# Second pass of an expert layer: rows of expert_v placed by the load of eight partitions

**Profile.** The page is one execution under the profiler, slowest core; times in us unless marked ns, Lnnn a source line. Parts: engine busy times, 40 slices in busy tenths (PEclk is TensorE's granted clock), DMA queues, the critical chain, the costliest instruction groups (busy, mean ns, idle before and its releaser), DMA issues.

```text
span 712.1 us, 8796 instructions; the slowest of 8 cores (698.4 to 712.1 us)
## 1 busy us (share of the span) xinstructions
PE 598.7 (84%) x3012; PEld 410.7 (58%) x3012; DVE 591.1 (83%) x880; ACT 452.0 (63%) x629; POOL 121.3 (17%) x95
## 2 busy tenths in 40 slices
PE   2799899999888989999888998998759789892555
PEld 1667688778656756679764455443336774392320
DVE  3899798898998999889769888888789898689800
ACT  2777977686868888978778777787646841041000
POOL 1000000010010000000010000000074584488610
PEclk9999999999999999999879888999979658787697
DMA  8999999999999999999999999999999999899992
GB/s 256 338 312 341 344 338 343 328 340 344 340 341 327 322 345 343 344 331 338 339 336 348 328 338 341 341 344 331 335 336 344 342 315 334 291 331 338 340 319 110
DMA packets 34220, 233.10 MB, mean 327 GB/s; under 512 B 5650, under 2 KB 5666, under 8 KB 5866
## 3 DMA queue, kind: packets, MB, share of 16 engines
q1 hardware_dynamic: 24048, 174.34, 72.4%
q0 software_dynamic: 9968, 58.13, 24.3%
q10 hardware_dynamic: 160, 0.07, 0.1%
HBM read 245.97 MB, written 0.26 MB: 346 GB/s over the span
## 4 chain that ended last, share of the span: by engine, by line
PE 37%; DMA 25%; DVE 24%; issue 6%; ACT 6%; DVEq 0%; POOLq 0%; SPq 0%; POOL 0%; ACTq 0%
DMA raw<-in_units 14%; DVE wlo L1371 10%; PE PS L880 6%; DMA raw<-in_expert_u,eidx 5%; PE PS L881 5%; PE PS L890 4%; DMA gx<-in_expert_v,vidx 4%; PE PS L891 4%; ACT whi L536 3%; PE PS L935 3%; PE PS L1294 2%; PE PS L875 2%; DVE raw L1731 2%; PE PS L877 2%; PE PS L876 2%
## 5 line engine op out<-in xcount | busy, mean ns | idle before, releaser
L1371 DVE TENSOR_TENSOR wlo<-raw,whi 128x1024 fp32r<-128x1024 f32 x328 | 389.7, 1234 | 38.6 <-ACT whi L536 18.5
L536 ACT ACTIVATE whi<-raw 128x1024 fp32r<-128x1024 f32 x328 | 333.8, 1053 | 100.4 <-DMA raw<-in_units 30.5
L880 PE MATMUL PS<-whi,xt 128*128 128x512 f32 x288 | 122.2, 424 | 10.8 <-DVE wlo L1371 10.4
L881 PE MATMUL PS<-wlo,xt 128*128 128x512 f32 x288 | 115.9, 403 | 0.0
L880 PEld LDWEIGHTS PS<-whi,xt 128*128 128x128 f32 x288 | 55.6, 193 | 31.3 <-DVE wlo L1371 13.9
L881 PEld LDWEIGHTS PS<-wlo,xt 128*128 128x128 f32 x288 | 55.7, 193 | 9.3
L890 PE MATMUL PS<-whi,heads_t 128*64 128x512 f32 x128 | 58.7, 458 | 2.8 <-DVE wlo L1371 2.7
L891 PE MATMUL PS<-wlo,heads_t 128*64 128x512 f32 x128 | 54.9, 429 | 0.0
L935 PE MATMUL PS<-const,ev 64*128 64x32 f32 (+2 forms) x272 | 36.8, 279 | 14.6 <-ACT ev L631 10.6
L935 PEld LDWEIGHTS PS<-const,ev 128*128 128x128 f32 (+1 forms) x272 | 35.0, 196 | 24.1 <-ACT ev L631 14.1
L1731 DVE SCALAR_TENSOR_TENSOR raw<-raw,xw 128x2048 f32<-128x2048 f32 x16 | 36.3, 2286 | 6.5 <-DMA raw<-in_expert_u,eidx 6.4
(11 more groups left out here) (386 smaller groups left out, 932.8 us busy)
## 6 DMA issues: line engine op xcount, KB each, us to landing
raw<-in_units SPq DMA_DIRECT2D x164, 1024.0 KB, 12.5
xs<-in_x_seq SPq DMA_DIRECT2D x2, 1024.0 KB, 9.2
raw<-in_expert_u,eidx POOLq DMA_INDIRECT x17, 21.3
x<-in_x_own POOLq DMA_DIRECT2D x1, 256.0 KB, 8.1
out<-ev SPq DMA_DIRECT2D x1, 256.0 KB, 2.1
raw<-in_expert_v,vidx POOLq DMA_INDIRECT x14, 14.7
gx<-in_expert_u,eidx POOLq DMA_INDIRECT x9, 16.5
gx<-in_expert_v,vidx POOLq DMA_INDIRECT x9, 24.1
```

Of the source, the lines that this page charges most:

```text
L536: act.activation(whi[:, u % HI, :], raw[:, n % RAW, (u % 2) * HW:(u % 2 + 1) * HW], ACT.Copy).then_inc(hi_made, 1)
L880: pe.matmul(PS[:, b % 2, :], x, vh, start=first, stop=False)
L881: mm = pe.matmul(PS[:, b % 2, :], x, vl, start=False, stop=last)
L1371: dve.tensor_tensor(wlo[:, u % LO, :], raw[:, n % RAW, (u % 2) * HW:(u % 2 + 1) * HW], whi[:, u % HI, :].bitcast(F32), ALU.subtract).then_ ...
```

**Old kernel.**

| what | value |
|---|---|
| median of three runs | 715.5 us (713.17 to 721.95) |
| the profiled execution's own time | 713.88 us |
| its span, slowest core (core 7) | 712.1 us |
| spans of cores 0 to 7 | 711.7, 704.0, 707.2, 698.4, 700.9, 707.5, 704.2, 712.1 us |
| granted TensorE clock, median of each die | 0.894, 0.901 |
| PE, DVE, ACT, POOL busy | 84%, 83%, 63%, 17% of the span |
| DMA | 233.10 MB, mean 327 GB/s |
| gathers (queue q0) | 9968 packets, 58.13 MB |

**Task.**

```python
def hybrid_layer(x, ...):                      # x: 1 x 256 x 2048
    ...                                        # projections, mLSTM branch, window attention
    x = x + y @ w_out
    x = x + peer(rms_norm(x, norm2_w), w_peer_q, sub_keys, expert_u, expert_v)

def peer(...):                                 # 8 heads, top 16 of 16384 experts for each token and head
    ...                                        # e_idx: (T, 8, 16), g = softmax(best)
    u = expert_u[eb]                           # rows of 2048 f32, 8 KB each
    act = gelu(einsum('thkd,td->thk', u, xb))
    return einsum('thk,thkd->td', gb * act, expert_v[eb])
```

**Change tried.**

`load` counts the rows that each partition has to carry from the first pass's expert_v (`last`) and from the second pass's expert_u (`alone`). `loads` sums them over eight partitions (four neighbours and the four that stand 64 partitions further) and adds to each partition a level of its own; `load_row`, `number_places` and `place_row` make of that an order of the partitions. `row_rank` numbers the rows of each slot that stand alone, and `move_rows` builds for each slot a 128x128 matrix `moved` with sixteen comparisons: it takes the n-th row of a slot to the partition that is n-th in the order. `moved` stands in `place_all` and `turn_weights` where the rotated unit matrix stood. The comparisons stand behind the second dot, and `keep_all`, which writes the row numbers, behind the fifth instead of the third. `list_products` waits for the comparisons. GpSimd makes the tables before the first gather.

```diff
--- before.py
+++ after.py
@@ -49,6 +49,7 @@
 LISTS = 2
 LISTED = LISTS * P
 ROW_AT, ROW_STEP = PK + 32, PK + 32
+PLACE_AT, MEMBERS = 64, 4
 PE_DOTS = (4, 9)
 MASK_AT = [P * (TOP * k - k * (k - 1) // 2) for k in range(TOP + 1)]
 
@@ -226,6 +227,11 @@
             act_u = sb(late, "act_u", [P, QUADS, TOP])
             act_g = sb(late, "act_g", [P, QUADS, TOP])
             spread = sb(late, "spread", [P, QUADS, TOP, OWN])
+            members_twice = sb(late, "members_twice", [P, 2, P])
+            load = sb(late, "load", [P, 2, 2])
+            rank_col = sb(late, "rank_col", [P, 1])
+            place_of = sb(late, "place_of", [P, 1])
+            row_rank = sb(late, "row_rank", [P, TOP])
         PS = ctx.enter_context(nc.psum_tensor("PS", [P, 8, BLK], F32))
 
         ident = const[:, C_ID:C_ID + P]
@@ -285,9 +291,12 @@
         prod_left = ev[:, 1, 64:192].rearrange("p (c s t) -> p c s t", c=2, s=LISTS)
         prod_piece = ev[:, 1, 192:288].bitcast(B16).rearrange("p (s c t) -> p s c t", s=LISTS, c=PARTS)
         list_spread = ev[:, 1, 288:352].rearrange("p (s t) -> p s t", s=LISTS)
+        level_row = spread[:, 1, 0:P // OWN, :].rearrange("p k t -> p (k t)")
         list_mask = same[:, 0:LISTS * TOP * P].rearrange("p (s c) -> p s c", s=LISTS)
         u_turned = same[:, 2 * TOP * P:6 * TOP * P].bitcast(F32).rearrange("p (s c) -> p s c", s=LISTS)
         half_turned = [t[:].rearrange("p k c -> p (k c)").bitcast(F32) for t in (hot_a, hot_b)]
+        moved = [same[:, MASK_AT[TOP] - 2 * 8 * P:MASK_AT[TOP]].bitcast(F32).rearrange("p (k c) -> p k c", k=8),
+                 merged_t[:, 8 * P:].rearrange("p (k c) -> p k c", k=8)]
         own_token = same[:, 6 * TOP * P:6 * TOP * P + 2 * TOP * PARTS * OWN].bitcast(F32)
 
         raw_landed = [sem(f"raw_landed{i}") for i in range(RAW)]
@@ -336,6 +345,7 @@
         ident_set, chosen, placed = sem("ident_set"), sem("chosen"), sem("placed")
         tables_set, list_set, list_mm, listed, flagged, placed_all = (
             sem("tables_set"), sem("list_set"), sem("list_mm"), sem("listed"), sem("flagged"), sem("placed_all"))
+        load_mm, load_set, moved_set = sem("load_mm"), sem("load_set"), sem("moved_set")
         lookup_set, u_turned_mm, u_turned_sb, lookup_mm, act_set = (
             sem("lookup_set"), sem("u_turned_mm"), sem("u_turned_sb"), sem("lookup_mm"), sem("act_set"))
         weights_set, w_turned, w_spread, list_merge_mm = (
@@ -472,8 +482,18 @@
 
             pool.wait_ge(hm_lo, 1)
             pool.wait_ge(x2_sq, 4)
-            pool.iota(place_no[:], [[P, LISTS], [1, P // LANES], [P // LANES, LANES]], base=0, channel_multiplier=0,
+            pool.iota(place_no[:], [[P, LISTS], [1, P // MEMBERS], [P // MEMBERS, MEMBERS]], base=0, channel_multiplier=0,
                       allow_small_or_imprecise_dtypes=True).then_inc(tables_set, 1)
+            pool.memset(load[:], 0.0).then_inc(upto_set, 1)
+            pool.memset(members_twice[:], 256.0).then_inc(upto_set, 1)
+            pool.wait_ge(upto_set, 4)
+            pool.affine_select(members_twice[:], members_twice[:], [[0, 2], [-MEMBERS, P // MEMBERS], [0, MEMBERS]], ALU.is_ge, 0.0,
+                               base=0, channel_multiplier=1).then_inc(upto_set, 1)
+            pool.wait_ge(upto_set, 5)
+            pool.affine_select(members_twice[:], members_twice[:], [[0, 2], [MEMBERS, P // MEMBERS], [0, MEMBERS]], ALU.is_ge, 0.0,
+                               base=MEMBERS - 1, channel_multiplier=-1).then_inc(upto_set, 1)
+            pool.iota(level_row, [[64 * 256 + 64, 2], [MEMBERS, P // 2 // MEMBERS], [16 * 256 + 1, MEMBERS]], base=0, channel_multiplier=0,
+                      allow_small_or_imprecise_dtypes=True).then_inc(upto_set, 1)
             pool.iota(iota_k, [[1, PK]], base=0, channel_multiplier=0, allow_small_or_imprecise_dtypes=True
                       ).then_inc(tables_set, 1)
             pool.iota(scan_row[:, PK:PK + 1], [[0, 1]], base=-PK, channel_multiplier=1, allow_small_or_imprecise_dtypes=True
@@ -1205,11 +1225,31 @@
                     mm = pe.matmul(PS[:, 2, n * P:(n + 1) * P], list_name[:, n:n + 1].to_broadcast([P, P]), ident, start=True, stop=True)
                 mm.then_inc(list_mm, 1)
 
+            def loads():
+
+                pe.wait_ge(load_set, 1)
+                pe.wait_ge(upto_set, 7)
+                for i in range(2):
+                    for by in (0, P // 2 // LANES):
+                        pe.matmul(PS[:, 3, 0:2], rotated(members_twice, by), load[:, i, :], start=(i == 0 and by == 0), stop=False)
+                pe.matmul(PS[:, 3, 0:2], level_row, ident[:, 0:2], start=False, stop=True)
+                pe.matmul(PS[:, 3, PLACE_AT:PLACE_AT + TOP], upto[:, 0, :], alone, start=True, stop=True).then_inc(load_mm, 1)
+
+            def load_row():
+
+                pe.wait_ge(load_set, 2)
+                pe.matmul(PS[:, 3, 2 * P:3 * P], rank_col[:].to_broadcast([P, P]), ident, start=True, stop=True).then_inc(load_mm, 1)
+
+            def place_row():
+
+                pe.wait_ge(load_set, 3)
+                pe.matmul(PS[:, 3, P:2 * P], place_of[:].to_broadcast([P, P]), ident, start=True, stop=True).then_inc(load_mm, 1)
+
             def place_all():
 
-                pe.wait_ge(flagged, 5)
+                pe.wait_ge(moved_set, TOP)
                 for k in range(TOP):
-                    mm = pe.matmul(PS[:, 1, 2 * k:2 * k + 2], rotated(ident_twice, k), choice[:, 1, k, :], start=True, stop=True)
+                    mm = pe.matmul(PS[:, 1, 2 * k:2 * k + 2], moved[k // 8][:, k % 8, :], choice[:, 1, k, :], start=True, stop=True)
                 mm.then_inc(placed_all, 1)
 
             def turn_own(i):
@@ -1282,7 +1323,7 @@
                 pe.wait_ge(weights_set, g // 2 + 1)
                 pe.wait_ge(act_set, g // 2 + 1)
                 for k in range(4 * g, 4 * g + 4):
-                    mm = pe.matmul(PS[:, 4 + g, (k % 4) * OWN:(k % 4 + 1) * OWN], rotated(ident_twice, k), w_diag[:, k, :],
+                    mm = pe.matmul(PS[:, 4 + g, (k % 4) * OWN:(k % 4 + 1) * OWN], moved[k // 8][:, k % 8, :], w_diag[:, k, :],
                                    start=True, stop=True)
                 mm.then_inc(w_turned, 1)
 
@@ -1334,6 +1375,9 @@
             list_out()
             values(0, 2)
             values(0, 3)
+            loads()
+            load_row()
+            place_row()
             place_all()
             list_products()
             name_columns(1)
@@ -1750,8 +1794,7 @@
                                               act_g[:, a, half], ALU.mult, ALU.mult))
                 left = gate[:, a, 1, half]
                 if a:
-                    step(dve.tensor_tensor(looked[:, half], left, alone[:, half], ALU.mult))
-                    dve.tensor_tensor(w_diag[:, half], looked[:, half].unsqueeze(2).to_broadcast([P, 8, OWN]),
+                    dve.tensor_tensor(w_diag[:, half], left.unsqueeze(2).to_broadcast([P, 8, OWN]),
                                       diag.unsqueeze(1).to_broadcast([P, 8, OWN]), ALU.mult).then_inc(weights_set, 1)
                 for c in range(PARTS):
                     step(dve.tensor_copy(piece[:, half, c], left))
@@ -1834,6 +1877,7 @@
 
                 at = slice(4 * g, 4 * g + 4)
                 if g == 0:
+                    dve.tensor_scalar(choice[:, 1], name[:, 1, :].unsqueeze(2).to_broadcast([P, TOP, 2]), -float(EXPERTS), None, ALU.add)
                     dve.wait_ge(list_mm, 5)
                     step(dve.tensor_copy(list_rows, PS[:, 2, 0:LISTED]))
                 for k in range(4 * g, 4 * g + 4):
@@ -1843,12 +1887,32 @@
                 dve.scalar_tensor_tensor(eidx[:, 1, at], listed_slot[:, at], float(EXPERTS), name[:, 1, at], ALU.mult, ALU.add
                                          ).then_inc(flagged, 1)
 
-            def note_alone():
-
-                dve.tensor_scalar(choice[:, 1, :, 1], listed_slot, -1.0, 1.0, ALU.mult, ALU.add)
-                dve.tensor_scalar(alone, listed_slot, -1.0, 1.0, ALU.mult, ALU.add)
-                dve.scalar_tensor_tensor(choice[:, 1, :, 0], listed_slot, float(EXPERTS), name[:, 1, :], ALU.mult, ALU.add
-                                         ).then_inc(flagged, 1)
+            def add_load():
+
+                dve.wait_ge(upto_set, 3)
+                dve.tensor_reduce(load[:, 0, 0:1], last[:, 0, :], AX.X, ALU.add)
+                step(dve.tensor_scalar(alone, listed_slot, -1.0, 1.0, ALU.mult, ALU.add))
+                dve.tensor_reduce(load[:, 1, 0:1], alone, AX.X, ALU.add).then_inc(load_set, 1)
+
+            def rank_rows():
+
+                dve.wait_ge(load_mm, 1)
+                dve.tensor_tensor(row_rank[:], PS[:, 3, PLACE_AT:PLACE_AT + TOP], alone, ALU.mult)
+                dve.tensor_copy(rank_col[:], PS[:, 3, 0:1]).then_inc(load_set, 1)
+
+            def number_places():
+
+                dve.wait_ge(load_mm, 2)
```

(21 more changed lines are left out.)

**After the run.** New time over old: 1.0105, so slower.

The changed kernel took 722.46 us (median of 6 runs, 717.93 to 728.24), the kernel before 714.52 us beside it. The ratio is 1.0105, with a 95% interval of 1.0067 to 1.0142: slower by some 7.5 us by the ratio, where 4 us less had been forecast. Ratios leave out slow executions, in which the cores of a die show a lower granted clock. The profiled execution took 717.93 us, with spans of 709.8 to 716.2 us. It is the shortest of the six, so its rows are read against each other and against the start of the second pass, and not as a total.

What follows compares the result with a forecast made beforehand. The prediction took the kernel near its end to be bound by gathers of expert rows. It took 4 us off 715.5 us for an evener end and charged nothing for later weights: 711.5 us, range 705.5 to 717.5.

Steps and rivals of the forecast that it cites:

- The last landing near 701 us, 4 us earlier: At the kernel's end: moving the second pass's expert_v rows to less loaded groups leaves some 2.5 us unevenness, winning 4 us.
- The weights were ready about 9 us before TensorE took them up: Second pass, slowest core: this slack, with gathers still queued, was to absorb weights coming some 7 us later.
- The gathers still queued hide the rest; I take nothing for it: Second pass: whatever weight delay the 9 us slack leaves is hidden by queued gathers, so 0 us was charged.
- The work on VectorE: Second pass: sixteen comparisons put 4 us ahead of fourteen dots, and the list products bring 3 us of new wait.
- the wait for the products: VectorE after the eighth dot, near 648 us: list products end near 651.5 us, so 3 us of new wait.
- the list products would start near 638 us: List products wait for comparisons and 4.84 us of placing, starting near 638 us instead of 625.53.
- The weights come some 7 us later: Second pass: 4 us of comparisons and 3 us of new wait on VectorE delay the weights by some 7 us.
- the ranking fits into VectorE's wait for the first row: Before the comparisons: ranking was to fit within VectorE's existing wait for the first row.
- the gather at 677.98 us: Near the end: taken as the last gather issued, landing 27.25 us later, with 3.52 us of matmuls following.
- The strongest way to the other side: 7 us pass into last weights and late gathers in full on cores with later VectorE; with 4 us won, 718.5 us.

**Why the prediction was wrong.**

The forecast was 711.5 us, 4 us less than before; it came to 722.46 us, 1.0105 of the kernel before. Two causes of about equal size are shown, and they add up: the new placing of the rows of expert_v, under which half of the DMA engines carry the end (0.6 to 0.7%), and the transposes of the lists' rows, which come so late that the lists' two gather buffers stop the gathers (0.6 to 0.7%). With both taken away, but all of the new counting, ranking and comparing still there, the kernel took 0.9976 (0.9946 to 1.0005). How much of the placing's cost comes from its wrong groups, and how much from moving rows by load at all, is open within the numbers below.

**"The last landing near 701 us, 4 us earlier", by groups of eight that carry less: the first failed step.** That the end was uneven was read rightly: the DMA engines were busy 0.75 and then 0.10 of the time in the last two windows before. I took it on trust that the groups of the change are what one DMA engine serves. They are not. With the rows dealt out over these groups in turn, and no loads counted, the last slots still came 2.48 us apart, eight rows of 309 ns; with groups of p and p + 32 instead of p + 64 they came 1.87 us apart, six rows. In the changed kernel 64 or 65 rows moved in each 2.48 us at the end: eight engines full, eight idle, since its levels put partitions 0 to 63 ahead of the rest in every slot, but for a few that differ by more than sixteen rows in load. With the rotated unit matrix back in its place the changed kernel took 1.0034 instead of 1.0105, and with the transposes early as well 0.9976 instead of 1.0036. The right groups alone took back less: 1.0097 instead of 1.0105 with late transposes, 0.9999 instead of 1.0036 with early ones.

The Trainium skill states the mapping ("DMA: Bandwidth & Descriptors", section "The descriptor swizzle"): for one transfer of 1 MiB to 128 partitions, an engine writes four neighbouring partitions and the four that stand 32 further, engines 0 to 7 the partitions below 64. These gathers of 128 rows agree: with rows dealt out in turn, 2.48 us with the groups 64 apart, 1.87 us with those 32 apart.

Mending the groups did not bring the 4 us either. With the loads counted in the right groups the changed kernel stayed at 1.0097, and with early transposes it came to 0.9999, not below the 0.9976 without packing. With the right groups and no loads counted it was 1.0052. So the counted loads themselves cost some 0.4% (1.0097 against 1.0052; the intervals, from 1.0071 up and to 1.0075, overlap a little, so this is likely and not shown). The likely reason, argued and not shown alone: what a group carried before no longer stands in its engine's queue once the queue has run dry near 645 us, and evening out a past that is done makes the rest uneven. The trace fits: in the last 2.48 us but one that kernel moves 9 to 58 rows, by core, and 83 to 110 without the counted loads. This reason does not reach the kernel with early transposes and the right groups: its queue did not run dry (DMA share 0.98 to 1.00 from 640 to 650 us on all cores), and it still won nothing.

**"The weights were ready about 9 us before TensorE took them up", and the 4 us beside it: slack counted twice.** The reading holds for the second half of the weights only. For the first half the slowest core of the kernel before shows the opposite: TensorE stood idle for 9.18 us until they came (timeline, core 7).

```profile
665.84 1.46 PE L1276 MATMUL PS<-parts,hot_a 128*128 128x96 bf16 x16 [9.18 <-DVE parts L1763]
```

The first values free the buffers of the last five gathers, so weights that come late delay these too. With the old placing and early transposes the last gather was issued at 690.4 us in the mean of the cores, 679.2 before. The queue did hide most of that, as forecast: the last row landed at 702.1 us, 700.7 before. But it did so with the very backlog that the packing was to share out. From the last issue to the last row passed 11.7 us instead of 21.5, and the end was already even without any packing, with 54 to 124 rows in the last 2.48 us but one instead of 6 to 82. With early transposes and the right groups the last issue was at 690.8 us and the last row at 703.3. By these numbers the sum used one slack twice, for the 4 us won and to cover the delay. They are readings of one profiled execution of each kernel. A packing whose last gathers are issued as early as before did not run, so it stays open whether it would win.

**"The gathers still queued hide the rest; I take nothing for it": the second failed step.** I followed the late transposes to VectorE's wait for the products, and not to the buffers that they hold. The twelfth slot's expert_u gather reuses a list's buffer, and every gather behind it waits too: GpSimd stood still for 21.7 us, and the DMA share from 640 to 650 us was 0.29 on the slowest core, against 1.00 before. With the transposes moved ahead of the placing the share was 1.00 again and the time 1.0036. With that order kept and only the release of the two buffers held back, it was 1.0153, with 9.3 us of DMA time lost between 630 and 660 us. A short delay is forgiven: in the kernel before, transposes held to the fifth dot cost nothing (0.9986), with 3.3 us of DMA time lost there in the mean of the cores, against 7.1 us after the change.

**The work on VectorE.** The sixteen comparisons, forecast at 4 us, took 4.1 us; the wait for the products, forecast at 3 us, was 5.5 us on core 0. The forecast that the list products would start near 638 us was about right for core 7, whose transposes started at 639.3 us. "The weights come some 7 us later" was too small: measured from the writing of the row numbers of the lists' gathers, the first weights came at 67.0 us in the mean of the cores, 54.0 us before, so 13 us later. And "the ranking fits into VectorE's wait for the first row" held on four cores only; on cores 0 to 3 its first wait took 7 to 11 us. Yet the kernel with all of this and neither of the two causes was not slower (0.9976; the mean of the cores' spans was 1 us longer), so VectorE's delay by itself is not what cost the time. This much of the step, that the slack takes it, was right. One row was misread besides: the gather at 677.98 us is the last but one, and the last was issued at 679.25 us.

**The strongest way to the other side** named 718.5 us by late weights and late gathers. The late gathers were real, the size was too small, and the packing's gain of 4 us that it kept was a loss of some 5.

**What to carry to other kernels.**

When a transfer is to be evened out over the DMA engines, first measure which partitions share an engine: deal rows out over the supposed groups in turn and read the step between landings; one with eight rows where six would do tells that the groups are wrong. When an engine's work is pushed back, ask which buffers it frees and follow these to the next issue, since a gather queue in order stops as a whole at the first buffer that isn't free. Loads that were carried before a queue ran dry are probably no reason to load a DMA engine less afterwards. And where one slack in a forecast hides a delay, it can't be won a second time: here the backlog of gathers stood for both.

**What the runs showed of the hardware that I had not expected.**

- The ranks come late on one half of the cores. From the writing of the row numbers of the lists' gathers to the first rank on VectorE it took 16.7 to 20.3 us on cores 0 to 3 of the changed kernel and 11.4 to 12.4 us on cores 4 to 7. In the kernels with groups 32 apart it was cores 4 to 7 that were slow (15.7 to 20.3 us, against 11.0 to 12.9 us). The profile books the time as issue time between matmuls or as a wait for an unknown queue, and on core 0 of the changed kernel 6.9 us pass between the end of the last recorded ranking matmul and VectorE's read. The cause is open.
- Moving the transposes forward slowed the products behind them. In the kernel with early transposes the 64 matmuls of the list products took 13.89 us on core 2, at a granted clock of 0.50 (the lower of the two levels, 1.2 GHz); in the changed kernel they took 7.26 us on core 0, at 1.00. Before the products that took 13.89 us TensorE had mostly waited for ranks and comparisons, from 623 to 630 us and again near 638 us. Here the timeline of TensorE with early transposes, core 2:

```profile
631.97 5.94 PE L1288 MATMUL PS<-const,raw 128*128 128x128 f32 x32
639.94 3.50 PE L1252 MATMUL PS<-choice,same 128*128 128x2 f32 x16 [2.03 <-DVE merged_t L1918]
643.31 3.55 PE L1252 MATMUL PS<-choice,merged_t 128*128 128x2 f32 x16
646.72 13.89 PE L1300 MATMUL PS<-xw_t,same 128*128 128x64 f32 x64
```
